# Mixture of experts: gated rows are added into the output by the scatter, instead of being stored, read back and summed

### What does this kernel compute?

```python
x = x + merged @ w_o[layer]
h2 = _rmsnorm(x, norm2_g[layer])
x = x + _hier_moe(h2, ...)      # top-1 group, top-2 SwiGLU experts in it

# _hier_moe, for the rows of each expert e
a = xb @ w_gate[e]
bb = xb @ w_up[e]
y_rows = (jax.nn.silu(a) * bb) @ w_down[e]
...
y = zeros.at[buf_tok].add(y_rows * buf_w[:, None])     # gate weight of the pair
```

### What was edited?

The residual x1 is stored into the output tensor itself instead of `x1_scratch`. ScalarE's copy of y out of PSUM multiplies each row by its gate, and GpSimd's scatter adds the rows to the output (`compute_op=ALU.add`), at the token's row. The gates are stored once as a table in DRAM and gathered for each block with an indirect DMA, 4 bytes a row, from an index that VectorE builds. Each scatter waits until the one before it has landed, in whichever buffer. The read-back, the final sum and the stores of the output are gone. Only the count of overflow blocks is worked out each time; the tables for them are built inside the branch.

```diff
-    def store_y(self, pool, i, b, n, column):
-        stored_due = held_value(pool, n * 16)
-        wait(pool, self.stored[b], stored_due)
-        self.nc.gpsimd.tensor_copy(self.y_row_of[b][:], self.y_idx[:, bass.ds(column, 1)]).then_inc(self.y_row_ready, 1)
-        rows_due, copies_due = held_value(pool, i + 1), held_value(pool, i + 1)
-        pool.wait_ge(self.rows_cleared, 1)
-        pool.wait_ge(self.y_row_ready, rows_due)
-        pool.wait_ge(self.y_copied, copies_due)
-        pool.indirect_dma_start(out=self.y_dram,
-                                out_offset=bass.IndirectOffsetOnAxis(ap=self.y_row_of[b][:, 0:1], axis=0),
-                                in_=self.y[:, b, :], in_offset=None, bounds_check=2 * S - 1, oob_is_err=False
-                                ).then_inc(self.stored[b], 16)
+    def add_y(self, pool, i, b, n, column, previous):
+
+        previous_due = held_value(pool, previous[1] * 16)
+        wait(pool, self.stored[previous[0]], previous_due)
+        self.nc.gpsimd.tensor_copy(self.gate_row_of[b][:], self.gate_idx[:, bass.ds(column, 1)]
+                                   ).then_inc(self.gate_row_ready, 1)
+        self.nc.gpsimd.tensor_copy(self.out_row_of[b][:], self.row_idx[:, bass.ds(column, 1)]
+                                   ).then_inc(self.out_row_ready, 1)
+        due, copied_due = held_value(pool, i + 1), held_value(pool, i + 1)
+        pool.wait_ge(self.rows_cleared, 1 + self.slots)
+        pool.wait_ge(self.gate_row_ready, due)
+        pool.indirect_dma_start(out=self.row_gate[b][:], out_offset=None, in_=self.gate_of_pair,
+                                in_offset=bass.IndirectOffsetOnAxis(ap=self.gate_row_of[b][:, 0:1], axis=0),
+                                bounds_check=2 * S - 1, oob_is_err=False).then_inc(self.gated[b], 16)
+        pool.wait_ge(self.x1_stored, 16 * TT)
+        pool.wait_ge(self.out_row_ready, due)
+        pool.wait_ge(self.y_copied, copied_due)
+        pool.indirect_dma_start(out=self.out,
+                                out_offset=bass.IndirectOffsetOnAxis(ap=self.out_row_of[b][:, 0:1], axis=0),
+                                in_=self.y[:, b, :], in_offset=None, bounds_check=S - 1, oob_is_err=False,
+                                compute_op=ALU.add).then_inc(self.stored[b], 16)
...
     def copy_y(self, act, i, b, n):
         act.wait_ge(self.used[5], i + 1)
         wait(act, self.stored[b], n * 16)
-        self.nc.scalar.copy(self.y[:, b, :], self.y_ps[:].rearrange("p c n -> p (c n)")).then_inc(self.y_copied, 1)
-
-
-def x1_into_raw(sp, x, blocks_done, x1_dram, raw, loaded, times):
-
-    tiles = x1_dram.rearrange("(h t p) d -> h p t d", h=4, p=P)
-    for h in range(4):
-        sp.wait_ge(x.w_lo_done[h], blocks_done)
-        sp.dma_start(raw[:, h, :].rearrange("p (t d) -> p t d", d=D), tiles[h]).then_inc(loaded, 16)
-    sp.wait_ge(loaded, 16 * 4 * times)
+        act.wait_ge(self.gated[b], n * 16 + 16)
+        self.nc.scalar.activation(self.y[:, b, :], self.y_ps[:].rearrange("p c n -> p (c n)"), ACT.Copy,
+                                  scale=self.row_gate[b][:, 0:1]).then_inc(self.y_copied, 1)
...
-            sp.wait_ge(r.x1_stored, 16 * TT)
-            x1_into_raw(sp, x, E, x1_dram, raw, x1_loaded, 1)
             def overflow(n):
+                sp.wait_ge(idx_ready, 2)
                 with sp.Fori(1, n + 1) as j:
                     expert = sp.value_load(over[0:1, bass.ds(j, 1)], min_val=0, max_val=E - 1)
                     x.load(sp, j + (E - 1), expert, (0, 1, 2))
-                stores_due, halves_due = held_value(sp, n * 16 + 16 * E // 2), held_value(sp, n + E)
+                stores_due = held_value(sp, n * 16 + 16 * E // 2)
+                sp.wait_ge(x.stored[1], 16 * E // 2)
                 sp.wait_ge(x.stored[0], stores_due)
-                x1_into_raw(sp, x, halves_due, x1_dram, raw, x1_loaded, 2)
             beyond_main(sp, overflow)
-            for b in range(2):
-                sp.wait_ge(x.stored[b], 16 * E // 2)
-            y_rows = y_dram.rearrange("(k t p) d -> t p k d", k=2, p=P)
-            for t in range(TT):
-                sp.dma_start(y_of(t), y_rows[t]).then_inc(y_loaded[t], 16)
...
             x.gather(pool, 1, 1, 1)
+            pool.wait_ge(gates_done, 1)
+            pool.dma_start(gate_dram, gates[:].rearrange("p k t -> p (k t)")).then_inc(gates_stored, 16)
             x.gather(pool, 2, 0, 2)
             x.gather(pool, 3, 1, 3)
-            x.store_y(pool, 0, 0, 0, 0)
+            pool.wait_ge(gates_stored, 16)
+            pool.wait_ge(gate_idx_ready, 1)
+            x.add_y(pool, 0, 0, 0, 0, (1, 0))
             x.gather(pool, 4, 0, 4)
-            x.store_y(pool, 1, 1, 0, 1)
+            x.add_y(pool, 1, 1, 0, 1, (0, 1))
             x.gather(pool, 5, 1, 5)
             with pool.Fori(1, E // 2 - 2) as j:
-                x.store_y(pool, j * 2, 0, j, j * 2)
+                x.add_y(pool, j * 2, 0, j, j * 2, (1, j))
                 x.gather(pool, j * 2 + 4, 0, j * 2 + 4)
-                x.store_y(pool, j * 2 + 1, 1, j, j * 2 + 1)
+                x.add_y(pool, j * 2 + 1, 1, j, j * 2 + 1, (0, j + 1))
                 x.gather(pool, j * 2 + 5, 1, j * 2 + 5)
             for i in range(E - 4, E):
-                x.store_y(pool, i, i % 2, i // 2, i)
+                x.add_y(pool, i, i % 2, i // 2, i, (1 - i % 2, (i + 1) // 2))
+            for b in range(2):
+                pool.wait_ge(x.stored[b], 16 * E // 2)
             def overflow(n):
+                pool.wait_ge(idx_ready, 2)
+                pool.wait_ge(gate_idx_ready, 2)
                 with pool.Fori(1, n + 1) as j:
                     x.gather(pool, j + (E - 1), 0, j + (E - 1))
-                    x.store_y(pool, j + (E - 1), 0, j + (E // 2 - 1), j + (E - 1))
+                    x.add_y(pool, j + (E - 1), 0, j + (E // 2 - 1), j + (E - 1), (0, j + (E // 2 - 1)))
             beyond_main(pool, overflow)
...
-            act.wait_ge(x1_loaded, 16 * 4)
-            for t in range(TT):
-                act.wait_ge(added, t + 1)
-                act.dma_start(out[0, t * P:(t + 1) * P, :], x1[:, t, :]).then_inc(out_stored, 16)
-            act.wait_ge(out_stored, 16 * TT)
...
+            def to_gates(cols):
+
+                link(v.tensor_copy(pair_int[:, cols], pair[:, cols]))
+                link(v.tensor_scalar(lane_part[:, cols], pair_int[:, cols], P - 1, 4, ALU.bitwise_and, ALU.logical_shift_left))
+                link(v.tensor_scalar(pair_int[:, cols], pair_int[:, cols], 7, None, ALU.logical_shift_right))
+                v.tensor_tensor(gate_idx[:, cols], pair_int[:, cols], lane_part[:, cols],
+                                ALU.bitwise_or).then_inc(gate_idx_ready, 1)
...
-                link(v.tensor_tensor(gates[:, 1, :], gates[:, 0, :], r.ratio[:], ALU.mult))
-
-            def beyond_blocks():
+                v.tensor_tensor(gates[:, 1, :], gates[:, 0, :], r.ratio[:], ALU.mult).then_inc(gates_done, 1)
+
+            def beyond_count():
                 link(v.scalar_tensor_tensor(out=more_than[:], in0=wide(count[:], TT - 1), scalar=1.0 / P,
                                             in1=rows(r.th[:, 1:TT], E, TT - 1), op0=ALU.mult, op1=ALU.is_gt))
                 link(v.tensor_reduce(more[:], more_than[:], AX_X, ALU.add))
                 link(v.tensor_tensor_scan(end[:], r.ones[:, 0:E], more[:], 0.0, ALU.mult, ALU.add))
+                v.tensor_copy(over[:, 0:1], end[:, E - 1:E]).then_inc(count_ready, 1)
+
+            def beyond_blocks():
+
                 link(v.tensor_tensor(begin[:], end[:], more[:], ALU.subtract))
...
-            beyond_blocks()
+            beyond_count()
             def overflow(n):
+                beyond_blocks()
                 with dve.Fori(1, n + 1) as j:
                     i = j + (E - 1)
                     x.x_lower(dve, i, 0)
...
                         x.w_lower(dve, i, h)
                     x.hidden(dve, i)
                     x.h_lower(dve, i)
-                dve.wait_ge(x1_loaded, 16 * 8)
             beyond_main(dve, overflow)
-            dve.wait_ge(x1_loaded, 16 * 4)
-            for t in range(TT):
-                dve.wait_ge(y_loaded[t], 16)
-                y = y_of(t)
-                for k, done in ((0, first), (1, added)):
-                    v.scalar_tensor_tensor(out=x1[:, t, :], in0=y[:, k, :], scalar=gates[:, k, t:t + 1],
-                                           in1=x1[:, t, :], op0=ALU.mult, op1=ALU.add).then_inc(done, 1)
-                    if k == 0:
-                        dve.wait_ge(first, t + 1)
...
-            pe.wait_ge(x.h_lo_done, E)
-            pe.wait_ge(beyond_hot, 2)
-            table(beyond_ps, beyond_row, range(TT), True, True).then_inc(beyond_tabled, 1)
             def overflow(n):
+                pe.wait_ge(x.h_lo_done, E)
+                pe.wait_ge(beyond_hot, 2)
+                table(beyond_ps, beyond_row, range(TT), True, True).then_inc(beyond_tabled, 1)
```

(63 more changed lines are left out.)

### What does the profiler show before the change?

How to read it: one execution, slowest core, us unless ns; L and a number is a source line. 1 busy time by engine, 2 the same in 40 slices (tenths; PEclk the granted TensorE clock), 3 DMA queues, 4 the chain that set the end, 5 groups by cost and what they waited for, 6 DMA issues and landing times. The chain is left out here.

```text
span 1441.3 us, 18468 instructions
## 1 busy us (share of the span) xinstructions
PE 1327.4 (92%) x6594; PEld 1101.4 (76%) x6594; DVE 858.7 (60%) x987; ACT 727.0 (50%) x820; POOL 209.6 (15%) x159
## 2 busy tenths in 40 slices
PE   6999999999789998999999599999999999999970
PEld 5778888888688887787887488888888888888850
DVE  4401111610266663655346698888888888888875
ACT  4412111222266665212433577777777777777730
POOL 0200000000193000000000222222222222222100
PEclk9999999999999999999999699999999999999985
DMA  5231111231300001343531899999999999999958
GB/s 221 73 110 66 48 54 44 88 104 49 105 23 30 1 0 38 119 145 127 166 132 74 337 359 376 374 378 376 378 383 379 382 384 380 379 375 378 372 199 350
DMA packets 78523, 300.94 MB, mean 209 GB/s; under 512 B 17808, under 2 KB 19216, under 8 KB 53904
## 3 DMA queue, kind: packets, MB, share of 16 engines
q1 hardware_dynamic: 62352, 268.89, 50.2%
q0 software_dynamic: 9216, 16.80, 3.1%
q10 hardware_dynamic: 6912, 14.68, 2.6%
HBM read 277.26 MB, written 39.85 MB: 220 GB/s over the span
## 5 line engine op out<-in xcount | busy, mean ns | idle before, releaser
L1493 DVE TENSOR_TENSOR moe_w_lo<-raw,moe_w_hi 128x2048 fp32r<-128x2048 f32 x192 | 430.7, 2284 | 44.4 <-ACT moe_w_hi L1489 44.4
L1489 ACT CAST moe_w_hi<-raw 128x2048 fp32r<-128x2048 f32 x192 | 356.4, 1909 | 7.2 <-DMA raw<-in_w_exp_gate_dram 6.8
L166 DVE TENSOR_TENSOR w_in_lo<-w_in_raw,w_in_hi 128x1024 f32 (+1 forms) x26 | 31.9, 1225 | 229.5 <-ACT w_in_hi L156 228.2
L106 PE MATMUL proj_acc_ps<-w_in_hi,h_hi 128*128 x384 | 149.6, 390 | 0.0
L108 PE MATMUL proj_acc_ps<-w_in_lo,h_hi 128*128 x384 | 149.4, 389 | 0.0
L107 PE MATMUL proj_acc_ps<-w_in_hi,h_lo 128*128 x384 | 149.4, 389 | 0.0
L1463 POOL DMA_INDIRECT y_scratch<-moe_y,moe_y_row_of x32 | 59.3, 1853 | 416.0 <-ACT moe_y L1560 416.0
L106 PE MATMUL moe_gate_ps<-moe_w_hi,moe_xt_hi 128*128 128x512 f32 x256 | 104.6, 408 | 2.8 <-DVE moe_xt_lo L1483 2.8
L106 PE MATMUL moe_y_ps<-moe_w_hi,moe_ht_hi 128*128 128x512 f32 x256 | 101.9, 398 | 2.1 <-DVE moe_ht_lo L1540 2.1
L106 PE MATMUL moe_up_ps<-moe_w_hi,moe_xt_hi 128*128 128x512 f32 x256 | 103.6, 405 | 0.0
L108 PE MATMUL moe_gate_ps<-moe_w_lo,moe_xt_hi 128*128 128x512 f32 x256 | 101.8, 398 | 0.0
(11 more groups left out here) (272 smaller groups left out, 2579.9 us busy)
## 6 DMA issues: line engine op xcount, KB each, us to landing
raw<-in_w_exp_gate_dram SPq DMA_DIRECT2D x64, 1024.0 KB, 9.5
raw<-in_w_exp_up_dram SPq DMA_DIRECT2D x64, 1024.0 KB, 7.8
raw<-in_w_exp_down_dram SPq DMA_DIRECT2D x64, 1024.0 KB, 7.3
w_in_raw<-in_w_in_dram SPq DMA_DIRECT2D x30, 512.0 KB, 3.6
merge_gate<-gates_scratch SPq DMA_DIRECT2D x32, 256.0 KB, 3.3
gates_scratch<-proj_staged ACTq DMA_DIRECT2D x24, 256.0 KB, 2.4
moe_w_hi<-y_scratch SPq DMA_DIRECT2D x6, 1024.0 KB, 10.9
norm_x<-in_x_dram SPq DMA_DIRECT2D x8, 512.0 KB, 11.0
```

Of the source, the lines that this page charges most:

```text
L106: nc.tensor.matmul(out, a_hi, b_hi, start=first, stop=False)
L166: eng.tensor_tensor(self.lo[:, c % 2, q * self.SL:(q + 1) * self.SL, :], self.raw[:, q % 2] if raw is None else raw, self.hi[:, c % 2, q * ...
L1489: self.nc.scalar.copy(self.w_hi[:, h, :], self.raw[:, h, :]).then_inc(self.w_hi_done[h], 1)
L1493: eng.tensor_tensor(self.w_lo[:, h, :], self.raw[:, h, :], self.w_hi[:, h, :].bitcast(F32), ALU.subtract).then_inc(self.w_lo_done[h], 1)
```

### How fast was the old version?

| | |
|---|---|
| median of 3 runs | 1441.93 us (1440.21 to 1444.43) |
| the profiled execution, its span | 1443.12 us, 1441.3 us |
| TensorE busy | 1327.4 us, 92% of the span |
| VectorE, ScalarE, GpSimd busy | 858.7, 727.0, 209.6 us |
| 900 to 1000 us: TensorE, VectorE, ScalarE, GpSimd busy | 100.00, 88.47, 75.42, 24.16 us |
| the same stretch: granted TensorE clock, DMA share, GB/s | 1.00, 0.98, 376 |
| 1370 to 1442 us: TensorE, VectorE, ScalarE, GpSimd busy | 25.47, 46.86, 12.69, 2.83 us |
| blocks in the profiled execution | 32, the branch for overflow isn't taken |

### What did the forecast say?

TensorE was taken to set the expert stage's pace, 18.0 us a block, until the new ring's 20.4 us turn exceeded it. From 1442 us, minus 33 for the tail, plus 72 for the blocks: 1481 us, range 1415 to 1535.

### Faster or slower?

Run time went up by 4.5%.

The changed kernel takes 1507.42 us (median of 4 runs, 1501.28 to 1510.41), the kernel before 1441.07 us on the same chips: a ratio of 1.0449, with a 95% interval of 1.0427 to 1.047. It is slower by about 66 us.

The account below looks back on a forecast made before the run.

Parts of the forecast that it names:

- the blocks: Expert stage: each block 2.4 us longer than the 18.0 us before, costing 72 us over some 30 blocks.
- the tail: After the last expert block: read-back, sum and stores of y go, only the last scatter remains; gives back 33 us.
- the ring: Expert stage: copy of y, scatter landing, gate gather, next copy wait on each other in turn; 20.4 us a turn.
- copy to issue: First part of a turn: from the start of ScalarE's copy of y to the scatter's issue, 1.9 us.
- scatter landing: Part of a turn: the scatter takes 9.7 us to land, before anything for adding.
- the add: Part of a turn: the scatter also reads the row it adds to, guessed at about 1 us more.
- index copies and waits: Part of a turn on GpSimd, before the gate gather: about 1.1 us.
- gates: Last part of a turn: landing of the gate gather, between 5.3 and 10.4 us, taken as 6.7 us.
- TensorE's own block: Expert stage: TensorE busy without a gap, one expert block every 18.0 us.
- The way to the other side: Gates land within 5 us, adding scatter within 9.7, turn under 18.0 us: 1409 us; faster by over 0.3% given 0.27.

### Why was the prediction right, and where its terms were off?

The prediction set a shorter tail against a new chain of waits in every block. It gave 1481 us, with a range of 1415 to 1535, and slower at 0.70. The kernel took 1507 us, so direction, range and main mechanism held. The change in time was 66 us where 39 were forecast: the blocks cost more and the tail gave less than forecast.

**The main cause.** The change makes each gather of gates wait until the previous block's scatter has landed, and the copy of y wait for those gates. Copy, scatter, landing, gather, landing, copy is a closed ring, and in the changed kernel it takes 20.96 us a block, against 18.02 us of a block before. With the gather of gates moved ahead of that wait, and nothing else changed, the kernel took 1431.05 us instead of 1507.42. That is 76 us from one wait. With the ring in place and the scatter only storing its rows, so that the output lacks the sums, the kernel still took 1483.36 us, 41 us over the kernel before.

**The ring.** Forecast at 20.4 us a turn, measured at 20.96. Its parts: copy to issue, forecast 1.9 us, measured 2.0; scatter landing, forecast 9.7 plus 1 for the add, measured 8.7 in the median, from 5.8 to 11.7; index copies and waits, forecast 1.1 us, measured 2.0 and 2.8 in two turns (one copy of 128 indices took 0.17 us in one and 2.25 us in the other, the long one beside VectorE's work on the weights); gates, forecast 6.7 us, measured 6.5 in the median. The index copies were the undersized term, the scatter's landing was 2 us oversized, and it is luck that the sum came within 0.6 us. The mean hides an alternation, in the two turns read 16.9 and 24.4 us: only 15 of the 31 turns end with a wait for gates. The scatter landed in 6.0 us where the DMA engines were 0.68 to 0.73 busy, and in 11.5 us where they were 0.91 to 1.04 busy. The prediction also left out that TensorE comes back from each stall at half its clock: in one such turn its next twelve products took 4.35 us instead of 2.72, with a granted clock of 0.50 in place of 1.00.

**The blocks.** The forecast set 2.4 us over 30 blocks, 72 us. Measured, as the time from the first copy of y to the last, were 2.94 us over 31 blocks, 91 us. In the profiled executions the kernel lost 58.2 us where 39 were forecast; of the missing 19 us this term holds 19, the tail 4, and 4 come off because the first copy of y was that much earlier, which the four edited kernels, whose first copy came from 2 us earlier to 4.5 us later than that of the kernel before, did not repeat.

**The tail.** Forecast at 33 us gained, measured at 29.0: the last scatter landed at 1493.3 us, inside the forecast 4 to 10 us after its issue, but the execution ended 6.2 us after that landing. The prediction let the program end with the landing. What the end waits for stays open: with a storing scatter the landing took 3.2 us instead of 5.9, and the end came no earlier behind the issue, 12.9 against 12.1 us.

**The add.** The prediction counted it as 1 us of latency in the ring. What it missed is that adding takes DMA time. With the ring cut by gathering the gates ahead of the wait, an adding scatter took 18.60 us a block and 1431.05 us in all, a storing one 17.60 us and 1403.71 us: 27 us. GpSimd's queue took 11.5% of the 16 DMA engines with the add and 8.1% without, weights landed in 12.3 against 9.8 us, and ScalarE came to wait for them. Before, the DMA engines were already busy for 0.98 of this stage, so there was no room for it. Inside the ring the same add was worth 24 us by the medians (1507.42 against 1483.36), a rough size, as the runs with the storing scatter spread over 17 us.

**What offset it.** TensorE's own block was taken as 18.0 us. With neither ring nor add it measured 17.60 us, with TensorE busy throughout: 0.42 x 31 = 13 us less than before. Nothing in the diff or the profile had said so. It hides part of the add's cost in the kernel of 1431.05 us, which beats the kernel before by 11 us although its blocks are 1.0 us longer than TensorE needs. How much of it reached the changed kernel, where half of the turns wait for gates, is not shown.

**The way to the other side.** The prediction gave 0.27 to a faster kernel, and priced its strongest case at 1409 us, for landings short enough to keep the turn under 18.0 us. With the adding scatter kept, the kernel with the gates gathered ahead came to 1431 us and the one without any gather of gates to 1429 us. So even with the ring out of the way some 20 us of that gain would have been missing.

The wait itself has to stay somewhere. The Trainium skill, "DMA: Bandwidth & Descriptors", section "Rules for kernel authors", says that an accumulating DMA reads its destination and writes it later, that another write in between is lost, and that one waits for the earlier DMA's semaphore. Two experts can hold the same token, so an adding scatter must follow the one before. No run here left that wait out. The runs show that it is free where only the next scatter hangs on it: in the kernel of 1403.71 us, which still has it, TensorE is busy without a gap, and in the kernel of 1428.73 us without gathers of gates no other engine waits for GpSimd.

The same page, section "Latency and other measured facts", gives the access latency of HBM as 0.2 us on average and 2 us at high load. The traces agree that load lengthens a landing: the adding scatter landed in 5.9 us behind the last block and, with the gates gathered ahead, in 10.5 us (median) beside weight loads at a DMA share of 0.98. But these 4.6 us are more than the difference between the page's two figures, so for a transfer beside weight loads the measured landing is what counts.

### What carries over to other kernels?

When a change makes a transfer wait for another's landing, write down the whole ring it closes, with landings measured at the load of that stage, and compare it with the period of the bottleneck: here 21 us against 18 decided the sign. Put such a wait directly ahead of the one operation that needs it, and issue what doesn't need it (here the gates) before. In a stage like this one, where the DMA engines were already 98% busy, price an accumulating DMA by the engine time it adds and not only by its landing.

### What was not expected of the hardware?

- With an adding scatter GpSimd's queue (q0), which also carries the gathers, took half as much again of the DMA engines' time for each byte: 11.5% against 8.1%, for 13.14 and 13.88 MB in the same 450 us. The scatter alone, behind the last block, took 11.6% of 13.5 us when it added and 4.3% of 14.2 us when it stored, that is 1.6 and 0.6 us of all 16 engines for the same 0.25 MB, and landed in 5.9 and 3.2 us.
- GpSimd's copy of 128 indices took 0.17 us in some turns and 2.25 us in others. In the changed kernel, from 900 to 1400 us, all 30 index copies of over 1 us ended within 0.05 us of the end of one of VectorE's subtractions on a weight half, and none of the 15 of under 0.25 us lay within one. That points to VectorE's work on the weights as what stretches them, but no run isolates it.
- With the changed program TensorE issues faster: 465 to 468 matmul records in each 100 us before, 475 to 478 with the gates gathered ahead and a storing scatter, both at a busy share of 1.00 and a granted clock of 1.00. The 24 products of one down projection start over 5.6 us before, and over 5.44 us in the changed kernel. All kernels of this study except the one before have it. Its cause stays open; the change also adds and removes buffers and so may move others in memory, but no run tested that.
